# Where the first loads of each expert stage are kept, and when their buffers count as free

## The chip, the cores and the metric

The kernel runs on one core of a Trainium2 chip. The metric is device time in microseconds of one execution; the kernel before took 1384.84 us (median of 3 runs, 1384.63 to 1385.26). The profile is one further execution, taken by the hardware profiler.

## The reference

A two-layer decoder trunk over 256 tokens of width 2048, all in float32. Each layer ends in a mixture of 16 experts; that stage carries nearly all of the bytes.

```python
def hier_moe(x, w_grp, b_grp, w_rt, b_rt, w_gate, w_up, w_down):
    # xt: 256 x 2048; grp_logits, exp_logits from xt; top-1 group, top-2 experts inside it
    ...
    h = jax.nn.silu(jnp.einsum("td,edf->tef", xt, w_gate)) * jnp.einsum("td,edf->tef", xt, w_up)
    y = jnp.einsum("tef,efd->td", h * gate[:, :, None], w_down)
    return y.reshape(B, S, D)

def reference(x, ...):
    for i in range(DEPTH):                       # DEPTH = 2
        if i < N_A_LAYERS:                       # layer 0: pooling mixer
            h = h + pool_mixer(rmsnorm(h, norm_mix[i]), pool_w[i], pool_scale[i])
        else:                                    # layer 1: shared k, v and attention
            k, v = shared_kv(h, kv_norm, w_kv, k_norm)
            h = h + stick_breaking_layer(rmsnorm(h, norm_mix[i]), k, v, w_q[j], q_norm[j], w_o[j])
        h = h + hier_moe(rmsnorm(h, norm_ffn[i]), ...)
    return h
```

One expert has three matrices of 4 MB, so the 16 experts of a layer are 192 MB.

## The kernel before, in words

The work comes in this order: the pooling mixer of layer 0 (a projection with 4 weight loads), the router of layer 0, its 16 experts, the projections for keys, queries and values with the attention, the output projection (16 weight loads), the router of layer 1, its 16 experts.

**Loads.** Weights arrive in loads of 1 MB (128 partitions of 8 KB). In each expert stage we number them from 0 to 191: twelve to an expert, the first eight alternating gate and up, the last four down. SyncE (SP) issues all of them from one queue, in the order of its program, and an instruction that waits there holds back all that stand behind it. Expert stages are written in `moe(l)` of SP's program (its loads stand on L429 for the ring, L462 for the extra buffers, L476 and L444 in the loops, the latter two loads in one, L494 to L498 for the last two experts).

**Buffers.** A load goes to one of 12 slots of a ring, or, for the first four experts only (loads 0 to 47, `AHEAD`), to one of 5 extra buffers. The extra buffers lie over memory that the stage before has used: numbers 0 to 2 over the three buffers `ws` of the projection units, 3 and 4 over `xr`, the router's rows. Load m goes to an extra buffer when m % 17 is 12 or more: 12 to 16, 29 to 33, 46 and 47. The others take ring slots in turn. Load 12 waits until all projection units have been used (`unit_used`), load 15 until the router's matmuls are done (`route_mm`), both in the order of SP's queue.

**What a load waits for.** A ring slot is free when the load that stood in it has been read: by VectorE for projection weights (`unit_lo`), by TensorE for experts (`slot_read`, counted in loads, raised by 2 after each pair of gate and up loads and by 1 after each down load). So loads 17 to 28 wait for the reading of loads 0 to 11, loads 34 to 45 for 17 to 28, loads 48 to 59 for 34 to 45, and from load 60 on each waits for the load 12 before it.

**Projection units.** A projection load is cut in two units. ScalarE and VectorE split a unit's weights into two parts in one of three buffers (`ws`, unit u in buffer u % 3), and TensorE multiplies them with the activations `xs` (L1597). The output projection ends with unit 135, the mixer's with unit 7.

**Experts on TensorE.** For each expert, `pair(i)` runs four blocks of gate and up matmuls (L1789, each block reads two loads), gathers the next expert's tokens (L1678), turns the hidden rows, and runs four blocks of down matmuls (L1827, one load each). `loaded` says where a load lies and waits for its landing. `y_hi`, `silu_g`, `hid` and `hidT` (8 KB to 22 KB of the shared memory `arena`) are written only once the first expert's gate and up loads have been read; before that, this memory is part of `xs`.

Of the kernel before, what the change touches and what calls it, by code (L numbers as in the profile page):

```python
# [8 lines left out]
BF16 = mybir.dt.bfloat16  # L9
# [5 lines left out]
P = 128  # L15
SEQ = 256
D = 2048
NT = SEQ // P
# [11 lines left out]
CAP = 64  # L30
NPAIR = EXP // 2
NBLK = 4
BLK = D // NBLK
SLOTS = 12
PAIR_SLOTS = 2 * SLOTS
EXTRA = 5

WIDE = SLOTS + EXTRA
PEELED = 2
AHEAD = PEELED * PAIR_SLOTS  # L40
EXTRA_USES = [sum(1 for m in range(AHEAD) if m % WIDE == SLOTS + j) for j in range(EXTRA)]
MOE_SLOTS = NPAIR * PAIR_SLOTS - sum(EXTRA_USES)
UNIT_BUFS = 3
EPS = 1e-6
# [44 lines left out]
def build(nc, x, norm_mix, norm_ffn, pool_w, pool_scale, kv_norm, w_kv, k_norm, w_q, q_norm, w_o,  # L89
          w_grp, b_grp, w_rt, b_rt, w_gate, w_up, w_down, table, bands, out):  # L90
    with ExitStack() as ctx:
        def sb(name, shape, dt=F32):
            return ctx.enter_context(nc.sbuf_tensor(name, shape, dt))

        def sem(name):
            return ctx.enter_context(nc.semaphore(name))


        ring = sb("ring", [P, SLOTS, 2048])
# [20 lines left out]
        KB = 1024  # L120
# [3 lines left out]
        def at(offset, name, shape, dt=F32):  # L124

            return nc.alloc_sbuf_tensor_at(name, shape, dt, offset=ARENA + offset)
# [35 lines left out]
        silu_g = at(16 * KB, "silu_g", [CAP, FF])  # L162
        hid = at(18 * KB, "hid", [CAP, FF])
        hidT = at(20 * KB, "hidT", [P, 2, KF, CAP])
        pick = at(22 * KB, "pick", [P, NT, 2, CAP], BF16)
        logitsT = at(24 * KB, "logitsT", [P, SEQ])
        putT = at(25 * KB, "putT", [P, SEQ], F32R)
        lg = at(26 * KB, "lg", [P, NT, 20])
# [15 lines left out]
        route4 = at(29 * KB + 512, "route4", [P, 3, NT, 4])  # L184
        route1 = at(30 * KB, "route1", [P, 8, NT, 5])
        extra = at(32 * KB, "extra", [P, EXTRA, 2048])

        o_silu = at(8 * KB, "o_silu", [P, FF])
        o_hid = at(10 * KB, "o_hid", [P, FF])
# [20 lines left out]


        slot_loaded = [sem(f"slot_loaded{j}") for j in range(SLOTS)]
        extra_loaded = [sem(f"extra_loaded{j}") for j in range(EXTRA)]
        slot_read = sem("slot_read")
        x_loaded = [sem(f"x_loaded{t}") for t in range(NT)]
        table_loaded = sem("table_loaded")
# [18 lines left out]
        unit_used = sem("unit_used")  # L235
# [58 lines left out]
        UNIT_ATT = 2 * NG  # L294
        UNIT_O = UNIT_ATT + 2 * NG * SLOTS
# [24 lines left out]
        RING_OF = {}  # L320
        EXTRA_OF = {}
        for m in range(NPAIR * PAIR_SLOTS):
            if m < AHEAD and m % WIDE >= SLOTS:
                EXTRA_OF[m] = (m % WIDE - SLOTS, m // WIDE)
            else:
                RING_OF[m] = len(RING_OF)
        LOAD_OF = {r: m for m, r in RING_OF.items()}
# [50 lines left out]
        BAND_BANKS = (0, 1, 2, 3, 0, 1, 6, 7)  # L378
        TURN_AT = 11
        WS_EXTRA = 3  # L380
        MIX_BANKS = (4, 2)

        PUT_BANKS = ((4, 5), (2, 3), (4, 5), (6, 7))
# [38 lines left out]
        def _(sp):  # L422
# [25 lines left out]

            def moe(l):
                n0 = START_MOE[l]  # L450
                for m in range(AHEAD):
                    e, part = m // SLOTS, m % SLOTS
                    if m in EXTRA_OF:
                        j, use = EXTRA_OF[m]
                        if use:
                            sp.wait_ge(slot_read, NPAIR * PAIR_SLOTS * l + m - WIDE + 1)
                        elif j == 0:
                            sp.wait_ge(unit_used, (UNIT_ATT, UNIT_O + 8 * NBLK)[l])
                        elif j == WS_EXTRA:
                            sp.wait_ge(route_mm, 4 * l + 1)  # L460
                        row = extra[:, j, :]
                        sp.dma_start(row.rearrange("p (k c) -> p k c", k=4) if part < 8 else row,  # L462
                                     expert_load(l, e, part)).then_inc(extra_loaded[j], 16)
                    else:
                        n = n0 + RING_OF[m]
                        load(n, expert_load(l, e, part), ring_view(n, part))
# [539 lines left out]
        def _(dve):  # L1006
# [339 lines left out]
            def mixed_in(g, t):  # L1346
# [4 lines left out]
                else:  # L1351
                    dve.wait_ge(unit_used, 2 * g + 2)
                mixed = ps[:, MIX_BANKS[g % 2] + t, :]
                nc.vector.tensor_tensor(mixed, mixed, scale_row[:, g % 2, :], ALU.mult).then_inc(mixed_done, 1)  # L1354
# [229 lines left out]
        def _(pe):  # L1584
# [60 lines left out]
            def moe(l, between=None):  # L1645
# [65 lines left out]
                def loaded(i, b, m, loop=None):  # L1711

                    if isinstance(i, int) and i < PEELED:
                        nth = PAIR_SLOTS * i + SLOTS * b + m
                        if nth in EXTRA_OF:
                            j, use = EXTRA_OF[nth]
                            pe.wait_ge(extra_loaded[j], 16 * (EXTRA_USES[j] * l + use + 1))
                            return extra[:, j, :]
                        n = n0 + RING_OF[nth]
                        slot_in(pe, n)  # L1720
                    else:
                        first = i if loop is None else loop
                        n = n0 + RING_OF[AHEAD] + PAIR_SLOTS * (first - PEELED) + SLOTS * b + m
                        if n not in seconds:
                            if loop is None:
                                slot_in(pe, n)
                            else:
                                slot_in(pe, n, i - loop, PAIR_SLOTS)
                    return slot(n)
# [266 lines left out]
            def pool_units(g):  # L1996
# [5 lines left out]
                pe.wait_ge(xs_lo, 2 * g + 2)  # L2002
                unit(2 * g, (4 * g, 4 * g + 1), True, False, read, bank=MIX_BANKS[g % 2])
                unit(2 * g + 1, (4 * g + 2, 4 * g + 3), False, True, bank=MIX_BANKS[g % 2])

# [187 lines left out]
```

## Time and profile before

| | us |
|---|---|
| median of 3 runs | 1384.84 |
| profiled execution, first to last instruction (span) | 1384.6 |
| what the median has beyond the span | 0.2 |
| TensorE busy | 1344.2 (97%) |
| VectorE, ScalarE busy | 556.2 (40%), 412.7 (30%) |
| bytes moved | 481.80 MB, mean 348 GB/s |

Matmuls are pipelined and their ends are modelled, so TensorE's 97% doesn't say that it is what bounds the kernel. The page's second part gives the DMA rate in 40 slices of 34.6 us each; the expert stages are its slices with 420 GB/s or more.

### The profile page before, as it was taken

What the parts mean: (1) busy time and instruction counts of PE and PEld (TensorE: products, weight loads), DVE (VectorE), ACT (ScalarE), POOL (GpSimd) and SP (SyncE); (2) the same over time, 40 slices, a digit from 0 to 9 for tenths busy, and PEclk for the clock granted to TensorE, in tenths of its full rate; (3) what the DMA queues carried; (4) which work ended last, traced back from release to release, by engine and by line L of the source; (5) the groups of instructions that cost most, each with busy time, mean ns of one, the idle gap of its engine ahead of it and who ended that gap; (6) DMA issues with size and microseconds to landing.
All of it is one profiled execution on the core that took longest, in us unless ns stands there. A gap on an engine that the chain in (4) does not pass through costs nothing.

```text
span 1384.6 us, 21994 instructions
## 1 busy us (share of the span) xinstructions
PE 1344.2 (97%) x9081; PEld 763.4 (55%) x9081; DVE 556.2 (40%) x906; ACT 412.7 (30%) x636; POOL 42.2 (3%) x35
## 2 busy tenths in 40 slices
PE   9899999999999999999999999999999999999997
PEld 8644444443334458888888877764444444334443
DVE  5813222232222246566665665552322323222223
ACT  5611111111101136665656565531111111111112
POOL 1200000000000000000000000110000000000000
PEclk9999999999999999999999999999999999999999
DMA  9999999999999999644545444579999999999997
GB/s 361 406 421 421 419 421 421 426 427 428 428 428 423 421 394 384 209 157 156 179 141 193 152 152 152 183 263 421 420 421 421 421 426 428 427 428 428 424 420 269
DMA packets 86657, 481.80 MB, mean 348 GB/s; under 512 B 6462, under 2 KB 6672, under 8 KB 47412
## 3 DMA queue, kind: packets, MB, share of 16 engines
q1 hardware_dynamic: 85988, 477.50, 85.7%
q10 hardware_dynamic: 432, 2.65, 0.5%
q8 instruction: 60, 0.98, 0.3%
q0 software_dynamic: 160, 0.52, 0.1%
q14 instruction: 17, 0.14, 0.0%
HBM read 478.56 MB, written 2.10 MB: 347 GB/s over the span
## 4 chain that ended last, share of the span: by engine, by line
issue 53%; PE 34%; DMA 7%; DVE 3%; POOL 1%; ACT 1%; SPq 1%; POOLq 0%; ACTq 0%; DVEq 0%
PE ps L1789 13%; PE ps L1597 7%; DMA ring<-in_moe_w_up 6%; PE ps L1827 5%; PE ps L1678 2%; PE ps L1843 2%; PE ps L1754 1%; PE ps L1755 1%; POOL head_rs L625 1%; DMA bias_row<-in_moe_b_rt 1%; DVE ws L1024 1%; PE ps L1882 1%; PE ps L1816 0%; DVE ps L1354 0%; DVE resid L1357 0%
## 5 line engine op out<-in xcount | busy, mean ns | idle before, releaser
L1789 PE MATMUL ps<-ring,xg 128*64 128x512 f32 x1664 | 388.2, 608 | 19.8 <-DMA ring<-in_moe_w_up 15.4
L1597 PE MATMUL ps<-ws,xs 128*128 128x512 f32 x1632 | 383.8, 393 | 2.6 <-DVE ws L1027 1.1
L1597 PEld LDWEIGHTS ps<-ws,xs 128*128 128x128 f32 x1632 | 304.0, 189 | 70.9 <-DVE ws L1027 3.6
L1789 PEld LDWEIGHTS ps<-ring,xg 128*64 128x64 f32 x1664 | 123.0, 139 | 255.0 <-issue 254.7
L1827 PE MATMUL ps<-ring,hidT 128*64 128x512 f32 x832 | 184.6, 595 | 0.0
L1027 DVE SCALAR_TENSOR_TENSOR ws<-ring,vecs,ws 128x512 fp32r<-128x512 f32 x192 | 134.3, 747 | 87.5 <-ACT ws L646 87.5
L1221 DVE TENSOR_TENSOR y_lo<-ps,y_hi 64x512 fp32r<-64x512 f32 x112 | 77.1, 688 | 191.6 <-ACT y_hi L710 188.9
L646 ACT ACTIVATE ws<-ring,vecs 128x512 fp32r<-128x512 f32 x192 | 127.3, 715 | 83.1 <-PE ps L1597 83.0
L1201 DVE TENSOR_TENSOR resid<-resid,ps 128x512 f32<-128x512 f32 x112 | 72.0, 684 | 170.8 <-PE ps L1755 170.8
L701 ACT ACTIVATE silu_g<-ps,slot_scale 64x512 f32<-64x512 f32 x28 | 19.1, 684 | 402.3 <-PE ps L1789 402.3
L710 ACT ACTIVATE y_hi<-ps 64x512 fp32r<-64x512 f32 x112 | 66.3, 592 | 209.2 <-PE ps L1827 207.2
L1827 PEld LDWEIGHTS ps<-ring,hidT 128*64 128x64 f32 x832 | 57.4, 137 | 105.3 <-issue 103.9
L1678 PE MATMUL ps<-pick,parts 128*128 128x64 bf16 x2880 | 94.0, 193 | 0.0
L1209 DVE SCALAR_TENSOR_TENSOR hid<-ps,slot_scale,silu_g 64x512 f32<-64x512 f32 x28 | 21.1, 752 | 177.3 <-ACT silu_g L701 177.0
L1678 PEld LDWEIGHTS ps<-pick,parts 128*128 128x128 bf16 x2880 | 87.2, 98 | 2.4
L1024 DVE TENSOR_TENSOR ws<-ring,ws 128x1024 fp32r<-128x1024 f32 x40 | 50.2, 1258 | 40.3 <-ACT ws L643 40.3
L1843 PE MATMUL ps<-ring,xg 128*64 128x512 f32 x256 | 57.5, 596 | 0.0
L1126 DVE TENSOR_TENSOR xg<-ps,ffn_gain 128x512 f32<-128x512 f32 x60 | 40.9, 682 | 41.0 <-PE ps L1678 41.0
L643 ACT ACTIVATE ws<-ring 128x1024 fp32r<-128x1024 f32 x40 | 41.3, 1054 | 30.6 <-PE ps L1597 30.2
L1754 PE MATMUL ps<-y_hi,putT 128*128 128x512 f32 x112 | 50.2, 448 | 0.0
L1754 PEld LDWEIGHTS ps<-y_hi,putT 128*128 128x128 f32 x112 | 20.9, 187 | 48.0 <-issue 41.4
L1755 PE MATMUL ps<-y_lo,putT 128*128 128x512 f32 x112 | 44.6, 398 | 0.0
(199 smaller groups left out, 825.0 us busy)
## 6 DMA issues: line engine op xcount, KB each, us to landing
ring<-in_moe_w_gate SPq DMA_DIRECT2D x72, 1024.0 KB, 13.9
ring<-in_moe_w_up SPq DMA_DIRECT2D x72, 1024.0 KB, 14.7
ring<-in_moe_w_down SPq DMA_DIRECT2D x72, 1024.0 KB, 15.0
ring<-in_moe_w_gate SPq DMA_DIRECT2D x24, 2048.0 KB, 15.7
ring<-in_moe_w_up SPq DMA_DIRECT2D x24, 2048.0 KB, 20.1
ring<-in_moe_w_down SPq DMA_DIRECT2D x24, 2048.0 KB, 18.5
ring<-in_w_kv SPq DMA_DIRECT2D x32, 1024.0 KB, 5.7
ring<-in_w_q SPq DMA_DIRECT2D x16, 1024.0 KB, 5.4
```

The source lines that it names most:

```text
L646: last = nc.scalar.activation(dst[:, k, :], four(n)[:, 2 * h + k, :], ACT.Copy, scale=vecs[:, gain + k:gain + k + 1])
L710: nc.scalar.activation(y[CAP * b:CAP * b + CAP, c, :], ps[CAP * h:CAP * h + CAP, 2 + c // 2, :], ACT.Copy).then_inc(y_hi_done, 1)
L1024: nc.vector.tensor_tensor(ws[:, b, 1], src, ws[:, b, 0].bitcast(F32), ALU.subtract).then_inc(unit_lo, 1)
L1027: last = nc.vector.scalar_tensor_tensor(out=ws[:, b, 1, k, :], in0=src[:, k, :], scalar=vecs[:, gain + k:gain + k + 1], in1=ws[:, b, 0, k, ...
L1201: nc.vector.tensor_tensor(rb, rb, ps[:, 4 + t, :], ALU.add).then_inc(resid_added, 1)
L1221: nc.vector.tensor_tensor(y_lo[c][CAP * b:CAP * b + CAP, :], ps[CAP * h:CAP * h + CAP, 2 + c // 2, :], y_hi[CAP * b:CAP * b + CAP, c, :].b ...
L1597: last = mm(ps[:, bank + t, :], xs[:, px, k, cols], ws[:, b, pw, j, :], start=(first and j == 0 and n == 0), stop=(last_unit and j == 1 an ...
L1678: last = mm(ps[:, 6 + k // 8, (k % 8) * CAP:(k % 8 + 1) * CAP], parts[:, s, t, k * P:(k + 1) * P], pick[:, t, e, :], start=(s == 0 and t = ...
L1754: mm(ps[:, 4 + t, :], putT[:, t * P:(t + 1) * P], y_hi[:, c, :], start=True, stop=False)
L1789: last = mm(ps[CAP * h:CAP * h + CAP, b, :], xg[:, b, k, :], both[h][:, j, :], start=(k == 0), stop=(k == KD - 1))
L1827: last = mm(ps[CAP * h:CAP * h + CAP, 2 + c // 2, :], hidT[:, b, k, :], down[:, c * BLK:(c + 1) * BLK], start=(k == 0), stop=(k == KF - 1))
L1843: last = mm(ps[CAP * h:CAP * h + CAP, b, :], xg[:, b, k, :], both[h][:, j, :], start=(k == 0), stop=(k == KD - 1))
```

## The change

Seven loads instead of five go outside the ring at the start of each expert stage. Two new buffers `early` (1 MB each) lie at 8 KB to 24 KB of the arena, where `y_hi`, `silu_g`, `hid` and `hidT` come to stand later, and take loads 6 and 7 of the first expert, once in each layer. `pick` moves from 22 KB to 31 KB. The extra buffers over `ws` no longer wait for the last projection unit together: each waits for the last unit that used its own `ws` buffer, and they are taken in the order of these units (buffers 1, 2, 0). In layer 1 these are units 133, 134 and 135. Loads 6 and 7 wait for the last unit of all.

The table of places changes with it. The ring now takes loads 0 to 5 and 8 to 13, then 19 to 30, then 36 to 47; the extra buffers take 14 to 18, then 31 to 35. Loads 19 to 24 wait for the reading of loads 0 to 5, loads 25 to 47 for the load 17 before each, and from load 48 on each waits for the load 12 before it.

```diff
+EARLY = 2
...
-EXTRA_USES = [sum(1 for m in range(AHEAD) if m % WIDE == SLOTS + j) for j in range(EXTRA)]
+FIRST = WIDE + EARLY
+EARLY_LOADS = (6, 7)
+ROUND = [m for m in range(FIRST) if m not in EARLY_LOADS]
+BEFORE = {m: m - WIDE if m - FIRST >= WIDE else ROUND[m - FIRST] for m in range(FIRST, AHEAD)}
+
+def place_of(m):
+    while m in BEFORE:
+        m = BEFORE[m]
+    return ("early", EARLY_LOADS.index(m)) if m in EARLY_LOADS else ("ring", None) if m < SLOTS + EARLY else ("extra", m - SLOTS - EARLY)
+
+PLACES = {m: place_of(m) for m in range(AHEAD)}
+ISSUE_ORDER = [m for m in range(SLOTS + EARLY) if m not in EARLY_LOADS] + [14, 15, *EARLY_LOADS, 16, 17, 18] + list(range(FIRST, AHEAD))
...
-        pick = at(22 * KB, "pick", [P, NT, 2, CAP], BF16)
+        pick = at(31 * KB, "pick", [P, NT, 2, CAP], BF16)
+        early = at(8 * KB, "early", [P, EARLY, 2048])
...
-            if m < AHEAD and m % WIDE >= SLOTS:
-                EXTRA_OF[m] = (m % WIDE - SLOTS, m // WIDE)
+            if m < AHEAD and PLACES[m][0] != "ring":
+                kind, j = PLACES[m]
+                EXTRA_OF[m] = (EXTRA + j, 0) if kind == "early" else (j, int(m in BEFORE))
...
+        EXTRA_BUFS = [extra[:, j, :] for j in (1, 2, 0, 3, 4)] + [early[:, j, :] for j in range(EARLY)]
+        LAST_UNITS = (UNIT_ATT, UNIT_O + 8 * NBLK)
+        def last_use(l, b):
+            return max(u for u in range(LAST_UNITS[l]) if u % UNIT_BUFS == b) + 1
...
-                for m in range(AHEAD):
+                for m in ISSUE_ORDER:
...
                         if use:
-                            sp.wait_ge(slot_read, NPAIR * PAIR_SLOTS * l + m - WIDE + 1)
-                        elif j == 0:
-                            sp.wait_ge(unit_used, (UNIT_ATT, UNIT_O + 8 * NBLK)[l])
-                        elif j == WS_EXTRA:
+                            sp.wait_ge(slot_read, NPAIR * PAIR_SLOTS * l + BEFORE[m] + 1)
+                        elif j < WS_EXTRA:
+                            sp.wait_ge(unit_used, last_use(l, (1, 2, 0)[j]))
+                        elif j < EXTRA:
                             sp.wait_ge(route_mm, 4 * l + 1)
+                        else:
+                            sp.wait_ge(unit_used, LAST_UNITS[l])
```

SP's queue at the start of the expert stage of layer 0, before: loads 6 to 16 and load 17 (`ring` and `extra` name the buffers).

```order
L429 DMA ring<-in_moe_w_gate 128x2048
L429 DMA ring<-in_moe_w_up 128x2048
L429 DMA ring<-in_moe_w_down 128x2048 [waits unit_lo] x4
L462 DMA extra<-in_moe_w_gate 128x2048 [waits unit_used]
L462 DMA extra<-in_moe_w_up 128x2048
L462 DMA extra<-in_moe_w_gate 128x2048
L462 DMA extra<-in_moe_w_up 128x2048 [waits route_mm]
L462 DMA extra<-in_moe_w_gate 128x2048
L429 DMA ring<-in_moe_w_up 128x2048 [waits slot_read]
```

The same place now, from load 10 on: loads 10 to 15, 6 and 7, 16 to 19.

```order
L455 DMA ring<-in_moe_w_down 128x2048 [waits unit_lo] x2
L455 DMA ring<-in_moe_w_gate 128x2048 [waits unit_lo]
L455 DMA ring<-in_moe_w_up 128x2048 [waits unit_lo]
L490 DMA extra<-in_moe_w_gate 128x2048 [waits unit_used]
L490 DMA extra<-in_moe_w_up 128x2048 [waits unit_used]
L490 DMA early<-in_moe_w_gate 128x2048 [waits unit_used]
L490 DMA early<-in_moe_w_up 128x2048 [waits unit_used]
L490 DMA extra<-in_moe_w_gate 128x2048 [waits unit_used]
L490 DMA extra<-in_moe_w_up 128x2048 [waits route_mm]
L490 DMA extra<-in_moe_w_gate 128x2048 [waits route_mm]
L455 DMA ring<-in_moe_w_up 128x2048 [waits slot_read]
```

Loads 6 and 7 have moved behind 14 and 15, and seven loads stand between the ring's first round and the first load that waits for a reading (now 19, before 17).

SP's queue farther on in the same stage, before: loads 42 to 51, the last ones of the third and fourth experts' buffers and the first of the fifth.

```order
L429 DMA ring<-in_moe_w_gate 128x2048 [waits slot_read]
L429 DMA ring<-in_moe_w_up 128x2048 [waits slot_read]
L429 DMA ring<-in_moe_w_down 128x2048 [waits slot_read] x2
L462 DMA extra<-in_moe_w_down 128x2048 [waits slot_read] x2
L429 DMA ring<-in_moe_w_gate 128x2048 [waits slot_read]
L429 DMA ring<-in_moe_w_up 128x2048 [waits slot_read]
```

The same place now: loads 42 to 49.

```order
L455 DMA ring<-in_moe_w_gate 128x2048 [waits slot_read]
L455 DMA ring<-in_moe_w_up 128x2048 [waits slot_read]
L455 DMA ring<-in_moe_w_down 128x2048 [waits slot_read] x4
L455 DMA ring<-in_moe_w_gate 128x2048 [waits slot_read]
L455 DMA ring<-in_moe_w_up 128x2048 [waits slot_read]
```

Loads 46 and 47 have moved from extra buffers into the ring, so that the ring's next twelve loads (48 to 59) take the slots of loads 36 to 47 and no longer those of 34 to 45.

## Rows read from the trace of the kernel before

**Rows 1.** The page's second part: GB/s in 40 slices of the span.
```profile
GB/s 361 406 421 421 419 421 421 426 427 428 428 428 423 421 394 384 209 157 156 179 141 193 152 152 152 183 263 421 420 421 421 421 426 428 427 428 428 424 420 269
```
**Rows 2.** Windows: stretch, length, busy of each engine, TensorE's clock, DMA share, GB/s.
```profile
60.00:70.00 10.00, 9.03 (x97) 4.90 (x97) 6.60 (x35) 2.91 (x7) 1.43 (x2) 1.00 0.95 369
150.00:200.00 50.00, 50.00 (x398) 22.04 (x396) 13.81 (x24) 6.48 (x12) 0.00 (x0) 1.00 1.01 420
1000.00:1100.00 100.00, 100.00 (x734) 42.13 (x734) 26.85 (x45) 13.61 (x25) 0.00 (x0) 1.00 1.01 421
```
**Rows 3.** Timeline of TensorE: start, length, instruction; in brackets the idle time before it.
```profile
278.67 0.65 PE L1789 MATMUL ps<-ring,xg 128*64 128x512 f32 x2 [1.96 <-DMA ring<-in_moe_w_up]
...
501.87 0.44 PE L1895 MATMUL ps<-ring,hidT 128*64 128x256 f32 x2 [0.60 <-DMA ring<-in_moe_w_down]
...
1143.39 1.12 PE L1789 MATMUL ps<-ring,xg 128*64 128x512 f32 x2 [2.74 <-DMA ring<-in_moe_w_up]
...
1299.95 1.12 PE L1789 MATMUL ps<-ring,xg 128*64 128x512 f32 x2 [2.10 <-issue]
```
**Rows 4.** Timeline of SP's issues in layer 1, around the router.
```profile
902.74 9.87 SPq L429 DMA_DIRECT2D ring<-in_moe_w_down  x3
918.08 0.33 SPq L462 DMA_DIRECT2D extra<-in_moe_w_gate  x1
...
921.74 0.43 SPq L462 DMA_DIRECT2D extra<-in_moe_w_gate  x1
...
931.48 0.43 SPq L429 DMA_DIRECT2D ring<-in_moe_w_gate  x1
...
948.84 0.33 SPq L429 DMA_DIRECT2D ring<-in_moe_w_up  x1
```
**Rows 5.** Timeline of TensorE: the last units of the output projection.
```profile
906.90 11.15 PE L1597 MATMUL ps<-ws,xs 128*128 128x512 f32 x48
```
**Rows 6.** SP's L429 from 846 to 913 us: issue to landing of single loads.
```profile
DMA to landing us min/median/max: 4.9/5.2/6.4
```
**Rows 7.** SP's L462, the two issues at 918.08 and 918.45 us: issue to landing.
```profile
DMA to landing us min/median/max: 5.1/6.7/8.2
```
**Rows 8.** SP's L429, the issue at 931.48 us (load 18, layer 1).
```profile
DMA to landing us min/median/max: 8.6/8.6/8.6
```
**Rows 9.** SP's L429, the issue at 948.84 us (load 25, layer 1).
```profile
DMA to landing us min/median/max: 9.2/9.2/9.2
```
**Rows 10.** Timeline of SP's issues in layer 0: loads 46 and 47, then 48 and 50.
```profile
127.73 4.68 SPq L462 DMA_DIRECT2D extra<-in_moe_w_down  x2
142.43 0.33 SPq L429 DMA_DIRECT2D ring<-in_moe_w_gate  x1
...
147.58 0.33 SPq L429 DMA_DIRECT2D ring<-in_moe_w_gate  x1
```
**Rows 11.** The same in layer 1.
```profile
991.66 4.68 SPq L462 DMA_DIRECT2D extra<-in_moe_w_down  x2
1006.37 0.33 SPq L429 DMA_DIRECT2D ring<-in_moe_w_gate  x1
...
1011.51 0.33 SPq L429 DMA_DIRECT2D ring<-in_moe_w_gate  x1
```
**Rows 12.** SP's L429, the issue at 142.43 us (load 48, layer 0).
```profile
DMA to landing us min/median/max: 8.4/8.4/8.4
```
**Rows 13.** SP's L429, the issue at 1006.37 us (load 48, layer 1).
```profile
DMA to landing us min/median/max: 8.8/8.8/8.8
```
**Rows 14.** SP's L462, the issue at 55.27 us (load 15, layer 0).
```profile
DMA to landing us min/median/max: 12.1/12.1/12.1
```
**Rows 15.** Timeline of TensorE: the first expert's fourth gate and up block, in each layer.
```profile
75.54 3.63 PE L1789 MATMUL ps<-ring,xg 128*64 128x512 f32 x15
...
939.49 3.63 PE L1789 MATMUL ps<-ring,xg 128*64 128x512 f32 x15
```

**Rows 16.** SP's L444, the issue at 1279.63 us (two loads of layer 1 in one).
```profile
DMA to landing us min/median/max: 20.2/20.2/20.2
```

More of the change, by code:

```diff
@@ L40 @@
 AHEAD = PEELED * PAIR_SLOTS
-EXTRA_USES = [sum(1 for m in range(AHEAD) if m % WIDE == SLOTS + j) for j in range(EXTRA)]
+FIRST = WIDE + EARLY
[7 more added lines that the diff above has]
+PLACES = {m: place_of(m) for m in range(AHEAD)}
+EXTRA_USES = [sum(1 for m in range(AHEAD) if PLACES[m] == ("extra", j)) for j in range(EXTRA)] + [1] * EARLY
+ISSUE_ORDER = [m for m in range(SLOTS + EARLY) if m not in EARLY_LOADS] + [14, 15, *EARLY_LOADS, 16, 17, 18] + list(range(FIRST, AHEAD))
 MOE_SLOTS = NPAIR * PAIR_SLOTS - sum(EXTRA_USES)
@@ L212, in build @@
         slot_loaded = [sem(f"slot_loaded{j}") for j in range(SLOTS)]
-        extra_loaded = [sem(f"extra_loaded{j}") for j in range(EXTRA)]
+        extra_loaded = [sem(f"extra_loaded{j}") for j in range(EXTRA + EARLY)]
         slot_read = sem("slot_read")
@@ L455, in moe @@
                         if use:
-                            sp.wait_ge(slot_read, NPAIR * PAIR_SLOTS * l + m - WIDE + 1)
-                        elif j == 0:
-                            sp.wait_ge(unit_used, (UNIT_ATT, UNIT_O + 8 * NBLK)[l])
-                        elif j == WS_EXTRA:
+                            sp.wait_ge(slot_read, NPAIR * PAIR_SLOTS * l + BEFORE[m] + 1)
+                        elif j < WS_EXTRA:
+                            sp.wait_ge(unit_used, last_use(l, (1, 2, 0)[j]))
+                        elif j < EXTRA:
                             sp.wait_ge(route_mm, 4 * l + 1)
-                        row = extra[:, j, :]
+                        else:
+                            sp.wait_ge(unit_used, LAST_UNITS[l])
+                        row = EXTRA_BUFS[j]
                         sp.dma_start(row.rearrange("p (k c) -> p k c", k=4) if part < 8 else row,
@@ L1717, in loaded @@
                             pe.wait_ge(extra_loaded[j], 16 * (EXTRA_USES[j] * l + use + 1))
-                            return extra[:, j, :]
+                            return EXTRA_BUFS[j]
                         n = n0 + RING_OF[nth]
```

## The prediction, made before the changed kernel ran

> **What bounds the kernel now.** I read the page's slices first, then windows, then the waits of TensorE, then SP's issues one by one. The slices show two long stretches at 420 GB/s and more, the expert stages, and between them the attention at 141 to 209 GB/s in most slices [rows 1]. Inside an expert stage the DMA share is 1.01 at 420 and 421 GB/s [rows 2]: the DMA engines never rest there, and a load of 1.0486 MB takes 1.0486 / 421 = 2.49 us. TensorE waits for a landing at 501.87 at the end of layer 0, and at 1143.39 in layer 1 [rows 3]. Its last long gap there, at 1299.95, is put down to "issue", but the two loads of that block land at 1279.63 + 20.2 = 1299.8 [rows 16], so it is a landing too. An expert stage therefore ends when its bytes have landed, plus a fixed tail, and a DMA that is a microsecond late in the stage makes the whole kernel a microsecond late.
>
> The beginning of a stage is different. TensorE's first wait for a landing in layer 0 comes at 278.67, in layer 1 at 1143.39 [rows 3]. Up to there it runs through a stock of landed loads at its own speed, and it is the reading that frees buffers. So over the first experts the question is whether a buffer is free by the time the DMA engines need it. What the reader is to see: the time at which load m is *read* is fixed in that stretch, whatever the DMA does.
>
> **The change, part by part.** No instruction is added on TensorE, VectorE or ScalarE, and SP issues the same 192 loads a stage; `pick` only lies elsewhere. I cost these at nothing: no engine does more, so no cover is needed. What changes is when SP may issue.
>
> *Earlier release in layer 1.* The last ring load of the first round is issued at 902.74 + 9.87 - 0.33 = 912.28, then nothing until 918.08, when the last projection unit is done [rows 4]. Unit 133 has been used by 906.90 and unit 134 halfway through the 11.15 us that follow, at 912.5 [rows 5]. So loads 14 and 15 go out right behind the last ring load. In layer 0 load 14 waits for unit 7, the last one, as load 12 did, so nothing moves there. The waits added for loads 15, 6, 7 and 16 hold back only each other and loads 17 and 18, which wait for the router's matmuls, later still.
>
> *Two more buffers.* In layer 1 the last ring load lands at 912.28 + 5.2 (the median of twelve loads that met an empty queue [rows 6]) = 917.5. Seven loads follow without a gap, since the last of them is issued by 921.74 as it is now: 917.5 + 7 x 2.49 = 934.9 for load 18. Before, load 18 lands at 931.48 + 8.6 = 940.1 [rows 4, 8]: 5.2 us sooner. Load 25 takes load 8's slot in both kernels, issued at 948.84 [rows 4]. It lands at 958.0 before [rows 9]; now the queue would have it at 934.9 + 7 x 2.49 = 952.3, but the issue allows 948.84 + 5.2 = 954.0. So 4.0 us are left. In layer 0 the DMA is near its rate already: 369 instead of 420 GB/s from 60 to 70 us [rows 2] is (420 - 369) / 420 x 10 = 1.2 us to be filled, and no more.
>
> *What is late next: load 48.* This is the part that decides. Before, loads 46 and 47 go to extra buffers, and load 48 takes the slot of load 34, a down load of the third expert: issued at 142.43 in layer 0 and 1006.37 in layer 1 [rows 10, 11]. It lands 8.4 and 8.8 us later, at 150.8 and 1015.2 [rows 12, 13]. Of these 8.4 and 8.8 a load that meets an empty queue needs 5.2, so the issue has 3.2 and 3.6 us in hand. Now loads 46 and 47 lie in the ring, and load 48 takes the slot of load 36, the first gate load of the fourth expert. That block is read when load 50 is issued now: 147.58 and 1011.51 [rows 10, 11]. This time is TensorE's own (no wait for a landing before 278.67 and 1143.39), so it stays.
>
> Layer 1: the DMA engines finish load 47 at 954.0 + 22 x 2.49 = 1008.8, ahead of the issue, and stand empty. Load 48 lands at 1011.51 + 5.2 = 1016.7, against 1015.2: 1.5 us late. Layer 0: 147.58 + 5.2 = 152.8 against 150.8: 2.0 us late. The sooner landings of the first loads are gone by then, however many there were: what load 48 waits for doesn't depend on them. From load 48 on the queue holds (load 60 waits for load 48's reading before and after), the DMA engines run at their rate, and lost time isn't given back. Sum: 2.0 + 1.5 = 3.5 us later.
>
> The bounds are those of the restart. The twelve loads onto an empty queue took 4.9 to 6.4 us [rows 6]: with 4.9 the sum is 147.58 + 4.9 - 150.8 + 1011.51 + 4.9 - 1015.2 = 2.9, with 6.4 it is 5.9. The second of two loads issued together onto an empty queue landed at 918.45 + 8.2 = 926.7, 3.5 us behind the first's 918.08 + 5.1 [rows 7], 1.0 more than 2.49; loads 48 and 49 go out together now, so that is up to 2.0 more, inside the upper bound with 5.2 (5.5). I take 5.2, the median, and no extra, because it is the value of twelve cases against one.
>
> The Trainium skill has another price for it: "DMA: Bandwidth & Descriptors", section "Anatomy of one DMA", fits a DMA (on the software queue) as about 2.0 us plus its bytes at 436 GB/s, which would be an estimated 4.4 us here, a sum of 1.9 us and a time of 1386.7; none of the twelve loads was that quick.
>
> The profiled span is 1384.6 and the median 0.2 above it; the difference of 3.5 us goes onto the median: 1384.84 + 3.5 = 1388.3.
>
> **Rivals.**
>
> *The head start lasts (faster).* The mechanism: TensorE reads the fourth expert's first block sooner than now, because its pace over the first experts hangs on landings after all. Then the slot of load 36 is free when the queue needs it and the 4.0 us of layer 1 and up to 1.2 of layer 0 are kept: 5.2 us, 1379.6. It decides from the point at which load 36 is read by 1008.8 - 2.7 = 1006.1 (5.2 less 2.49 being the delay from issue to the first byte). For it: the head start itself is sure, and the DMA bounds the stage. Against it: no wait for a landing in either stage before 278.67 and 1143.39 [rows 3].
>
> The Trainium skill's "DMA: Bandwidth & Descriptors", section "Rules for kernel authors", speaks for it: issue a DMA early and wait for it late, and its fixed cost is overlapped; the issue at 918.08 that meets an empty queue agrees.
>
> *The delay at load 48 is smaller (within).* If load 48 follows its issue by 4.9 us, the shortest of the twelve, and TensorE frees the slot half a microsecond sooner in each layer, 3.5 - 2 x 0.3 - 2 x 0.5 = 1.9 us are left: 1386.7. For it: the two delays are small differences of larger numbers. Against it: nothing that the trace shows lets TensorE be sooner there.
>
> *Loads 6 and 7 come too late (slower).* They now follow 14 and 15. In layer 0 load 7 comes fourth behind the first round, where load 15 lands now, at 55.27 + 12.1 = 67.4 [rows 14], and the block that reads it begins at 75.54 [rows 15], 8 us later. In layer 1 it lands at 934.9 - 3 x 2.49 = 927.4 and is read at 939.49. Only if they were more than 8 us late would the first expert stall and everything behind it, load 36 too; a stall of 2 us would make 1390.3.
>
> *The change doesn't do what it says.* Loads 14 and 15 stand behind the last ring load in SP's queue, so their release cannot act before 912.28. If they don't get out early even then, load 48 still decides, and the time is that of the forecast.
>
> **How the numbers follow.** Less than 0.2%, 2.8 us, can't be told from no change. Forecast (load 48 waits, 1387.7 to 1390.7, likeliest 1388.3): 0.70, of which some 0.06 fall under 2.8 us by the scatter of the runs. Smaller delay: 0.14. Head start lasts: 0.10. Late loads 6 and 7: 0.06. So faster 0.10, same 0.14 + 0.06 = 0.20, slower 0.64 + 0.06 = 0.70. The range of 8 in 10 takes in the forecast's own and the smaller delay: 1386.2 to 1390.8.
>
> **What would show it.** Right: SP's issue of load 48 at the time at which load 50's was, a landing 5 us behind it, a dent in the GB/s around 1009 to 1014 and, smaller, around 147 to 150 us; load 18 of layer 1 landing 5 us sooner against the stage's start; no wait of TensorE for a landing in the first four experts. Wrong: a queue that is still full when load 48 is issued, or a fourth expert read sooner than now against the stage's start.

## The result and the profile after

The changed kernel takes 1389.96 us (median of 6 runs, 1388.50 to 1390.31) against 1385.05 (6 runs, 1384.09 to 1387.13). The ratio of the two is 1.0032 (95% interval [1.0021, 1.0042]), which is 4.4 us more [2.9, 5.8]. The profiled execution took 1390.02 us, and its span is 1387.9, 3.3 us more than the span of before.

The page of the changed kernel, second part, GB/s in 40 slices of 34.7 us; it answers to [rows 1].

```profile
GB/s 355 419 421 421 377 421 422 426 425 428 430 426 425 420 396 387 210 167 154 181 133 193 159 152 152 183 310 391 421 370 421 421 425 427 428 429 427 424 420 288
```

Three slices that ran at 419 to 421 before now have a dent: the fifth (139 to 174 us, 377), the 28th (937 to 972 us, 391) and the 30th (1006 to 1041 us, 370). The 27th (902 to 937 us) moved more than before, 310 against 263. So bytes went ahead at the start of layer 1, and the DMA engines paused twice behind that, and once in layer 0.

SP's issues in the changed kernel at the start of layer 1 (start, length, line, transfer); they answer to [rows 4].

```profile
914.67 0.33 SPq L455 DMA_DIRECT2D ring<-in_moe_w_up  x1
915.04 0.43 SPq L490 DMA_DIRECT2D extra<-in_moe_w_gate  x1
917.76 0.33 SPq L490 DMA_DIRECT2D extra<-in_moe_w_up  x1
920.48 0.33 SPq L490 DMA_DIRECT2D early<-in_moe_w_gate  x1
...
924.14 0.52 SPq L490 DMA_DIRECT2D extra<-in_moe_w_gate  x1
...
951.24 0.33 SPq L455 DMA_DIRECT2D ring<-in_moe_w_up  x1
```

Load 14 goes out 0.37 us behind the last ring load, where load 12 had to wait 5.8 us before. The row at 924.14 is load 18, the one at 951.24 load 25. What they took from issue to landing, load 18 first; this answers to [rows 8, 9].

```profile
DMA to landing us min/median/max: 14.1/14.1/14.1
...
DMA to landing us min/median/max: 6.6/6.6/6.6
```

Now the place at which the prediction put the loss. SP's issues of loads 48 and 49, first in layer 0, then in layer 1, with the down loads before them in layer 1; they answer to [rows 10, 11].

```profile
147.72 0.33 SPq L455 DMA_DIRECT2D ring<-in_moe_w_gate  x1
148.09 0.43 SPq L455 DMA_DIRECT2D ring<-in_moe_w_up  x1
...
993.70 5.05 SPq L455 DMA_DIRECT2D ring<-in_moe_w_down  x3
...
1013.92 0.33 SPq L455 DMA_DIRECT2D ring<-in_moe_w_gate  x1
1014.29 0.43 SPq L455 DMA_DIRECT2D ring<-in_moe_w_up  x1
```

And the landings of the two loads 48, in the same order [rows 12, 13 before].

```profile
DMA to landing us min/median/max: 5.0/5.0/5.0
...
DMA to landing us min/median/max: 5.2/5.2/5.2
```

Load 48 is issued 5.3 us later than before in layer 0, and it lands in 5.0 us instead of 8.4: it met an empty or all but empty queue (load 47 landed 0.5 us before its issue in layer 1, 0.7 us behind it in layer 0). The windows show how empty (stretch, length, busy of PE, PEld, DVE, ACT and POOL, TensorE's clock, DMA share, GB/s).

```profile
146.00:148.00 2.00, 2.00 (x12) 0.64 (x10) 1.70 (x3) 0.71 (x2) 0.00 (x0) 1.00 0.14 57
148.00:150.00 2.00, 2.00 (x12) 0.66 (x10) 0.00 (x0) 0.00 (x0) 0.00 (x0) 1.00 0.58 160
150.00:152.00 2.00, 2.00 (x12) 0.72 (x10) 0.00 (x0) 0.00 (x0) 0.00 (x0) 1.00 1.01 426
...
1010.00:1012.00 2.00, 2.00 (x14) 0.58 (x10) 0.86 (x2) 1.46 (x3) 0.00 (x0) 1.00 0.57 238
1012.00:1014.00 2.00, 2.00 (x12) 0.71 (x10) 1.90 (x3) 0.91 (x2) 0.00 (x0) 1.00 0.05 20
1014.00:1016.00 2.00, 2.00 (x12) 0.72 (x10) 0.00 (x0) 0.00 (x0) 0.00 (x0) 1.00 0.52 119
1016.00:1018.00 2.00, 2.00 (x13) 0.58 (x9) 0.00 (x0) 0.00 (x0) 0.00 (x0) 1.00 0.96 401
```

TensorE is busy for the whole of every row while the DMA share falls to 0.14 and to 0.05. TensorE is not held up here; it is the loads that are held up by TensorE's reading. The bill comes at the end of the stage. That this reading hangs on no landing is seen in its timeline: the changed kernel's first block of layer 1, and its first wait for a landing after it (answers to [rows 3]).

```profile
929.83 3.65 PE L1817 MATMUL ps<-ring,xg 128*64 128x512 f32 x16
...
1147.27 3.68 PE L1817 MATMUL ps<-ring,xg 128*64 128x512 f32 x8 [4.23 <-DMA ring<-in_moe_w_up]
```

Layer 1's first block stands at 929.83, and TensorE waits for no landing until 1147.27. Before, it began at 927.43 and the wait at 1143.39 was 2.74 us.

**One table for all kernels.** A trace is cut at a few landings. "First block" is the start of the first expert's first gate and up block; in layer 1 all times are counted from it, so that what happens ahead of the stage drops out.

| kernel (as named below) | L0 first block | L0 load 48 lands | L0 last load lands | to L1 first block | L1 load 48 lands | L1 last load lands | span |
|---|---|---|---|---|---|---|---|
| before | 63.47 | 150.86 | 507.37 | 420.05 | 87.77 | 443.94 | 1384.6 |
| before again | 62.70 | 150.98 | 507.63 | 419.46 | 88.07 | 444.17 | 1384.2 |
| changed | 63.61 | 152.77 | 509.14 | 420.68 | 89.29 | 445.58 | 1387.9 |
| changed again | 62.64 | 152.06 | 508.53 | 420.39 | 89.16 | 445.24 | 1388.3 |
| 1: 46, 47 extra | 62.04 | 150.81 | 507.28 | 419.55 | 85.96 | 443.13 | 1382.8 |
| 2: before, 46, 47 ring | 61.85 | 153.00 | 508.90 | 420.34 | 91.68 | 448.08 | 1389.8 |
| 3: release only | 62.09 | 151.02 | 507.69 | 419.66 | 87.47 | 443.62 | 1383.2 |
| 4: early only | 64.05 | 150.88 | 507.26 | 419.55 | 86.39 | 442.65 | 1382.0 |
| 5: before, wait 36 | 61.97 | 151.19 | 507.56 | 420.05 | 89.26 | 445.41 | 1385.1 |
| 5 again | 61.71 | 150.89 | 507.18 | 421.87 | 89.48 | 445.52 | 1386.6 |
| 6: before, wait 38 | 62.67 | 155.32 | 511.65 | 420.11 | 92.63 | 448.67 | 1394.8 |
| 7: 1 with wait 36 | 61.95 | 151.21 | 507.41 | 420.39 | 89.14 | 445.24 | 1385.7 |
| changed, late block | 63.87 | 153.06 | 509.31 | 421.42 | 89.38 | 445.39 | 1390.3 |
| 1, late block | 64.87 | 150.51 | 507.11 | 423.95 | 86.10 | 442.38 | 1386.3 |

Between the two pairs of before and changed, load 48 of layer 1 is 1.5 and 1.1 us late, and the last load 1.6 and 1.1. In layer 0 it is 1.9 and 1.1, and the last load 1.8 and 0.9. Time lost at load 48 is hardly given back.

### The profile page after: what moved, and what is told of

The parts are those of the page before. It is cut to its first block, busy times and chain, and to the rows that moved or that the text cites. A ratio compares the mean times of both kernels' runs of the same rounds, so it can differ in the third digit from the quotient of the medians.

```text
span 1387.9 us, 21994 instructions
## 1 busy us (share of the span) xinstructions
PE 1345.0 (97%) x9081; PEld 763.8 (55%) x9081; DVE 556.2 (40%) x906; ACT 412.4 (30%) x636; POOL 42.3 (3%) x35
## 4 chain that ended last, share of the span: by engine, by line
issue 53%; PE 33%; DMA 8%; DVE 3%; POOL 1%; ACT 1%; SPq 0%; POOLq 0%; ACTq 0%; DVEq 0%
PE ps L1817 12%; PE ps L1625 7%; DMA ring<-in_moe_w_up 6%; PE ps L1855 5%; PE ps L1706 2%; DMA ring<-in_moe_w_down 2%; PE ps L1871 1%; PE ps L1782 1%; POOL head_rs L653 1%; PE ps L1783 1%; DVE ws L1052 1%; DMA resid<-in_x 1%; PE ps L1844 0%; PE ps L1923 0%; DVE ps L1382 0%
```

## The experiments

**Theory: the reading of load 36 gates load 48.** Its rivals: the two new buffers or the release order cost time by themselves; or loads 6 and 7 come late. The first four kernels share a chip and 27 runs of before (median 1384.57).

*1. Loads 46 and 47 back in extra buffers.* With everything else of the change, loads 48 and 49 then take the slots of loads 29 and 30, and load 50 that of load 36, as before.

```diff
+BEFORE.update({46: 31, 47: 32})
...
+        uses = [0] * EXTRA
...
-                EXTRA_OF[m] = (EXTRA + j, 0) if kind == "early" else (j, int(m in BEFORE))
+                EXTRA_OF[m] = (EXTRA + j, 0) if kind == "early" else (j, uses[j])
+                if kind == "extra":
+                    uses[j] += 1
```

> The changed kernel, but loads 46 and 47 go to extra buffers again (a third use of the two that held loads 31 and 32). Load 48 then takes the ring slot of load 29, and loads 50 to 59 wait for the load 14 before each. Theory (the loss is load 48's wait for the reading of load 36): load 48 is issued with load 47 and lands 2.5 us behind it in both layers, the head start of some 1 us in layer 0 and 2 us in layer 1 is kept to the end, so about 3 us less than the kernel before (1382) and about 7 less than the changed one. Rival 1 (the early loads, their order or the moved buffers cost the time at the start of a stage): it stays near 1389. Rival 2 (a head start is worth nothing, something else sets the pace): as before, 1385.

Measured: 1384.07 us, ratio 0.9996 [0.9987, 1.0005]. The loss is gone, so neither the two new buffers nor the release nor the places of loads 6 and 7 make it. SP's issues of loads 46 to 48 in this kernel, in layer 1, and of load 50:

```profile
995.42 7.24 SPq L494 DMA_DIRECT2D extra<-in_moe_w_down  x2
1002.70 0.43 SPq L459 DMA_DIRECT2D ring<-in_moe_w_gate  x1
...
1010.91 0.33 SPq L459 DMA_DIRECT2D ring<-in_moe_w_gate  x1
```

And its windows at the place where the changed kernel stands still:

```profile
146.00:148.00 2.00, 2.00 (x12) 0.66 (x10) 0.19 (x1) 0.00 (x0) 0.00 (x0) 1.00 1.01 414
...
1010.00:1012.00 2.00, 2.00 (x14) 0.58 (x9) 0.92 (x2) 0.00 (x0) 0.00 (x0) 1.00 1.01 422
1012.00:1014.00 2.00, 2.00 (x12) 0.71 (x10) 0.00 (x0) 0.00 (x0) 0.00 (x0) 1.00 0.99 397
```

Load 48 is out right behind load 47, 8.2 us ahead of the load that needs load 36 read, and the DMA share stays at 0.99 to 1.01. But the gain that was expected (1382) failed to show. At the end of layer 1 0.8 to 1.0 us of the head start is left in the trace, less than the runs can tell.

*2. The kernel before, with loads 46 and 47 in the ring.* The same switch without the change.

```diff
-EXTRA_USES = [sum(1 for m in range(AHEAD) if m % WIDE == SLOTS + j) for j in range(EXTRA)]
+EXTRA_USES = [sum(1 for m in range(AHEAD - 2) if m % WIDE == SLOTS + j) for j in range(EXTRA)]
...
-            if m < AHEAD and m % WIDE >= SLOTS:
+            if m < AHEAD - 2 and m % WIDE >= SLOTS:
```

> The kernel before, with loads 46 and 47 in the ring instead of extra buffers, and nothing else: no early loads, no earlier release. Theory: load 46 waits for the reading of load 34 (issued near 1006.4 in layer 1), load 48 for that of load 36 (147.6 and 1011.5); load 48 lands near 152.8 and 1016.7, 2.0 and 1.5 us late, so about 3.5 us slower than before, the same as the changed kernel (1388 to 1389). Rival 1: as before, 1385, since the early loads are gone. Rival 2: as before.

Measured: 1391.92, ratio 1.0051 [1.0037, 1.0065]: slower, as the theory has it, but by 7 us, twice what it gave. SP's issues of loads 46 and 47 (in one row) and 48 in layer 1:

```profile
1008.18 2.04 SPq L429 DMA_DIRECT2D ring<-in_moe_w_down  x2
1013.33 0.33 SPq L429 DMA_DIRECT2D ring<-in_moe_w_gate  x1
```

From issue to landing, loads 46, 47 and 48:

```profile
DMA to landing us min/median/max: 5.1/5.1/5.1
...
DMA to landing us min/median/max: 7.4/7.4/7.4
...
DMA to landing us min/median/max: 7.6/7.6/7.6
```

Here loads 46 and 47 wait for their slots too, and are issued one by one onto a nearly empty queue at 1008.18, 1009.90 and 1013.33. They land at 1013.3, 1017.3 and 1020.9: 4.0 and 3.6 us apart, not 2.49. That puts load 48 at 91.68, 2.4 us beyond what its own wait makes (89.2 to 89.3 in the changed kernel). The theory's place holds; it had no price for three loads in a row that each wait for a slot.

*3. The earlier release alone,* in the kernel before.

```diff
+        EXTRA_BUFS = [extra[:, j, :] for j in (1, 2, 0, 3, 4)]
...
-                        elif j == 0:
-                            sp.wait_ge(unit_used, (UNIT_ATT, UNIT_O + 8 * NBLK)[l])
+                        elif j < WS_EXTRA:
+                            sp.wait_ge(unit_used, last_use(l, (1, 2, 0)[j]))
```

> The kernel before, with the extra buffers over ws given free one by one in the order 1, 2, 0, and nothing else. Theory: in layer 0 nothing moves (load 12 still waits for the last unit); in layer 1 loads 12 and 13 go out at 912.7 to 915 instead of 918, the five loads are done by 930, load 17 lands 5.2 us after its issue at 931.1 instead of 6.6, so 1 to 1.4 us sooner from there to the end: 1383.7. Rival 1, if it is the release that costs: slower than before. Rival 2: 1385.

Measured: 1385.16, ratio 1.0001 [0.9992, 1.0010]. Load 18 lands 11.3 us after the first block, not 12.7, and at the end of layer 1 0.3 to 0.6 us is left. The gain of 1 to 1.4 us that was expected doesn't show in the runs.

*4. The two early buffers alone:* kernel 1 with one line put back.

```diff
-                            sp.wait_ge(unit_used, last_use(l, (1, 2, 0)[j]))
+                            sp.wait_ge(unit_used, LAST_UNITS[l])
```

> The first experiment with all ws buffers waiting for the last unit again: early loads 6 and 7, loads 46 and 47 in extra buffers, no release one by one. Theory: layer 0 as in the first experiment (about 1 us gained); in layer 1 seven loads go out at 918 to 922, load 18 lands near 938.1 to 939.1 instead of 940.1, so 1 to 2 us gained there: 1382 to 1383, at most 1 us behind the first experiment. Rival 1, if it is the early loads that cost: slower than before. Rival 2: 1385.

Measured: 1385.04, ratio 1.0002 [0.9992, 1.0012]. The last load of layer 1 lands 1.3 to 1.5 us sooner after the first block, and the runs don't show it: 1382 to 1383 was expected. Neither half of the change has a cost or a gain that the runs can tell (their intervals end at 1.0010 and 1.0012, 1.4 and 1.7 us).

**The wait by itself.** If the theory is right, one line must make the loss in the kernel before, and one more step of reading must make it larger. The next three ran on another chip, beside 11 runs of before (1385.14).

*5. The kernel before, with load 48 held until load 36 is read.* The line stands ahead of the loop that issues load 48.

```diff
+                sp.wait_ge(slot_read, NPAIR * PAIR_SLOTS * l + 36 + 1)
```

> The kernel before with one line more: SP waits for the reading of load 36 before it issues load 48 (in place of load 34's). Buffers, order and early releases are those of before. Theory: load 48 is issued 84.1 us after the first expert block's start in both layers, as in the changed kernel, and lands 5.2 us behind, 2.0 and 1.5 us late: 3.5 us slower than before in all (1388), nearly the whole of what the changed kernel lost. Rival 3 (what costs is the restart of a queue that ran empty, seen in the second experiment as 3.6 to 4.1 us between landings in place of 2.49): 1 to 2 us more in each layer, 1390 to 1392. Rival 1 (the early loads cost): as before.

Measured: 1390.33, ratio 1.0041 [1.0028, 1.0054], 5.7 us more. One line, no new buffer and no moved load, and the loss of the change is there. Two windows of it:

```profile
146.00:148.00 2.00, 2.00 (x12) 0.58 (x10) 0.12 (x1) 0.00 (x0) 0.00 (x0) 1.00 0.52 107
...
1010.00:1012.00 2.00, 2.00 (x12) 0.66 (x10) 1.67 (x3) 0.69 (x2) 0.00 (x0) 1.00 0.36 152
```

The pauses stand where the changed kernel has them, and they are smaller: in layer 1 this kernel has no head start to lose, in layer 0 its first block began 1.6 us earlier (61.97 against 63.61), so that load 36 was read earlier. The time lies over the theory's 1388 and in the range of rival 3 (1390 to 1392), the price of a restarted queue. The trace doesn't bear rival 3 out: loads 48, 49 and 50 of layer 1 land 89.26, 91.75 and 94.22 us after the first block, 2.5 us apart, as in a full queue. Where the rest of the 5.7 us lies this trace doesn't show.

*6. The same with load 38,* one block farther.

```diff
+                sp.wait_ge(slot_read, NPAIR * PAIR_SLOTS * l + 38 + 1)
```

> The same line with load 38 in place of 36: the suspected wait is made 3.44 us longer in each layer. Theory: load 48 lands 5.4 and 4.9 us later than before, 10.4 us slower in all (1395), that is 6.9 more than with load 36. If lost time were made good later in the stage, it would be less than that; if the queue's restart has a price of its own, it is paid once here as with load 36, and the difference between the two stays 6.9.

Measured: 1397.23, ratio 1.0090 [1.0074, 1.0107], 6.9 us over kernel 5. A wait that ends one block later (some 3.65 us) costs about one block in each layer: load 48 lands 3.4 us later after the first block in layer 1 and 4.1 us later in layer 0, where the first block itself began 0.7 later.

*7. Kernel 1 with the line of kernel 5.*

```diff
+                sp.wait_ge(slot_read, NPAIR * PAIR_SLOTS * l + 36 + 1)
```

> The first experiment (the changed kernel with loads 46 and 47 in extra buffers) with the same line, the wait for load 36 before load 48. Theory: the changed kernel's time comes back, 1388.5 to 1390, though 46 and 47 lie in extra buffers; some 5 us more than the first experiment, since the head start of layer 1 (load 47 landed 83.5 us after the first block's start, load 48 could at 86.0) is thrown away too. Rival (it was the place of loads 46 and 47, not the wait): as the first experiment, 1384.

Measured: 1390.83, ratio 1.0043 [1.0030, 1.0056]. Loads 46 and 47 are in extra buffers here, as before the change, and the loss is back. Its window in layer 1:

```profile
1010.00:1012.00 2.00, 2.00 (x12) 0.69 (x10) 1.87 (x3) 0.88 (x2) 0.00 (x0) 1.00 0.08 33
```

The head start of kernel 1 (load 48 at 85.96) ends in a longer pause (0.08 against 0.36 in kernel 5) and the same landing: 89.14 and 89.26. That is the theory's claim in one pair: what comes ahead of the wait is lost at the wait.

**How large is the loss?** The runs give 4.4 us (changed), 5.7 (kernel 5) and 6.0 (kernel 7) for the wait on load 36, the traces at the two ends of stages 2.0 and 3.4 in the changed kernel, less in kernel 5. The runs that follow look into this.

*Before again, changed again.* One more profile of each.

> The kernel before, profiled once more. The trace that the prediction rests on has a span of 1384.6 us, and the experiments' spans stand 1.7 to 2.0 us under their own times, so that trace may belong to an execution of about 1386.5, over the median. Expected: a span of 1382.5 to 1383.5, load 48 landing at the same distance from the first block's start within 0.5 us in layer 1 (87.8), and the difference in places where single loads land 1 to 1.5 us late.

> The changed kernel, profiled once more. The first expert block of layer 0 began between 61.9 and 64.1 us after the span's start in the traces so far, and weights stream from the start on at the DMA engines' rate, so the later this block, the later load 48's slot is free against the stream. Expected: load 48 of layer 0 lands 89.2 us after that block's start whatever it is, load 48 of layer 1 89.3 after its own; the span is 1386.5 with a block at 62 and 1388 with one at 63.6.

Measured: 1386.33 with a span of 1384.2, and 1390.37 with a span of 1388.3. Both spans missed what was expected: the first lies 0.7 us over its range, the second 1.2 us over what the two points given make of a block at 62.64 (1387.1). Load 48 came within 0.5 us of what was expected. The rows "again" of the table show why layer 0 varies: the first block began at 62.64 in the changed kernel and load 48 landed at 62.64 + 89.42.

*5 again.*

> The kernel before with the wait for load 36, profiled once more: its profiled execution (span 1385.1, first block at 61.97) was 3 us quicker than its four others (1388.2 to 1389.2). Theory: the others had a later first block; with one at 63.5 to 64 the span is 1387 to 1388. Rival 3: the block is as early as in the first profile and the span still 1388, then something that neither the first block nor load 48 shows makes the difference.

Measured: 1388.74, span 1386.6. The first block of layer 0 stood at 61.71, earlier than in the first trace, and layer 0 lost nothing; yet the execution was 1.4 us longer than the first. The 1.8 us more lie between the layers (421.87 against 420.05). A late first block is not what made this execution slower (more under "The end of a stage").

*The first block of layer 0 held back* by 68 more filler matmuls ahead of it (34 rounds of two), in the changed kernel and in kernel 1.

```diff
-                keep_clock(WARM_ROUTE)
+                keep_clock(WARM_ROUTE + 34 * (l == 0))
```

> The changed kernel with 68 more of the small matmuls that TensorE runs while it waits for the router of layer 0 (they compute nothing that is used), so that the first expert block of layer 0 begins about 2.5 us later. Layer 1 is left alone. Theory: load 48 waits for TensorE, so the delay goes through to the end in full: 2.5 us more than the changed kernel, 1392.5. Rival (the stage is bound by the stream from the start, a late block is caught up): less than 1 us more.

> The first experiment (loads 46 and 47 in extra buffers) with the same late router in layer 0. Theory: load 48 no longer waits, and load 19 has 5 us in hand; only load 25, which waits for the reading of load 8, has none, and loses up to 1.5 us: 0.5 to 1.5 us more than the first experiment, 1384.6 to 1385.6, and 7 us less than the changed kernel with the late router.

Measured: 1391.01, ratio 1.0040 [1.0025, 1.0056], and 1386.55, ratio 1.0009 [1.0000, 1.0017]. TensorE in the changed kernel with the fillers, the fillers and then the first block:

```profile
55.69 5.74 PE L1671 MATMUL ps<-counters 128*128 128x128 bf16 x100
...
63.87 1.51 PE L1817 MATMUL ps<-ring,xg 128*64 128x512 f32 x6
```

The fillers moved the first block by 0.3 to 1.2 us only, not by 2.5, so the first run decides little. The second says more: its first block came 2.8 us later than in kernel 1 (64.87 against 62.04), and the last load of layer 0 landed at 507.11 against 507.28. Without the wait on load 36 the loads don't care when the first block begins; with it, load 48 of the changed kernel came at 153.06, 89.2 us after a first block at 63.87. But the time does care: 1386.55 lies over the 1384.6 to 1385.6 that were expected, and 4.4 us more stand between the layers (423.95 against 419.55).

**The end of a stage.** Most of what lies between a layer's last landing and the next block doesn't move. From ScalarE's last copy of `last_y_hi` (the last expert's output) in layer 0 to the first block of layer 1 it is 416.7 to 416.9 us in all fourteen traces. What scatters, from 2.7 to 7.1 us, is the time from the last landing to that copy, and it goes with the time at which TensorE comes to the last loads. In kernel 1 TensorE still waits for a landing 2.7 us before the last one; with the late block its only wait there is for VectorE:

```profile
504.61 1.95 PE L1927 MATMUL ps<-ring,hidT 128*64 128x256 f32 x16 [0.59 <-DMA ring<-in_moe_w_down]
...
507.63 0.50 PE L1797 MATMUL ps<-last_y_hi,last_putT 128*128 128x512 f32 x1 [1.03 <-DVE last_y_lo L1282]
```

Four traces have TensorE's last wait for a landing in layer 0 at 2.7 us before the last landing, and "to L1 first block" is 419.5 to 419.7 there. Seven have it at 5.3 to 5.5 us before (420.1 to 420.7), and three have none in the last 15 us ("5 again" and the two with the late block: 421.4 to 424.0). There the bytes had landed and TensorE was late, so TensorE ended the stage.

One difference between "5 again" and the first trace of kernel 5 is the clock. In both TensorE waits until loads 162 and 163 have landed (at 437.0 and 436.8 us), for 1.17 us in the first trace and for 2.34 us in "5 again". Windows of the two, in that order:

```profile
434.00:444.00 10.00, 8.83 (x44) 3.24 (x40) 0.00 (x0) 0.00 (x0) 0.00 (x0) 1.00 0.99 423
...
434.00:444.00 10.00, 7.66 (x30) 2.49 (x28) 0.00 (x0) 0.00 (x0) 0.00 (x0) 0.83 1.00 425
```

The granted clock behind that wait is 1.00 (2.4 GHz) in the first and 0.83 in the second, that is, a third of the 10 us at 1.2 GHz. In the first trace TensorE comes to the last loads early enough to wait for one (0.64 us, 5.3 us before the last landing), in the second it doesn't. No run varies the clock alone, so how much of the lateness is the clock's is not shown.

## Why the prediction was right, point by point

**The bound held over the first experts, and not quite at the end.** TensorE's reading over the first experts hangs on no landing: SP issues load 48 84.1 us after the first block, and in the six traces of kernels that hold load 48 for load 36's reading (changed twice, 5 twice, 7, and changed with the late block), load 48 lands 89.1 to 89.5 us after the first block, in both layers, all twelve times. But the step "when its bytes have landed, plus a fixed tail" doesn't hold to the microsecond: the tail of layer 0 varies by 4.3 us from trace to trace with TensorE's arrival at the last loads ("The end of a stage").

**The earlier release** did what the step said for load 14, out at 915.04, right behind the last ring load. Load 15 came 2.7 us later, at 917.76, not right behind; load 13 landed at 919.83, so the queue was not empty in between.

**The head start was smaller than forecast, and it didn't matter.** Load 18 lands 8.4 us after the first block against 12.7: 4.3 sooner, not 5.2 (one landing on the way came 3.5 us behind the one before, not 2.49). Load 25 needed 6.6 us from issue to landing instead of 5.2 and was 2.7 sooner, not 4.0. Load 47 lands 83.6 after the first block against 85.3: 1.7 sooner, not 3.9. In layer 0 there was none of the 1.2 us: load 47 lands at 148.40, before at 148.38, although the dent of [rows 2] is not there. The same window of the changed kernel, and then of kernel 5, which starts layer 0 as the kernel before does:

```profile
60.00:70.00 10.00, 8.90 (x95) 4.91 (x97) 6.72 (x35) 3.02 (x7) 1.56 (x2) 1.00 1.01 419
...
60.00:70.00 10.00, 9.57 (x115) 5.12 (x116) 5.36 (x30) 1.70 (x3) 0.00 (x1) 1.00 1.02 421
```

The dent of 369 GB/s belonged to the execution that the prediction read. Kernel 5 runs at 421 there without the change, the kernel before once more at 404, and load 47 lands at 147.7 to 148.6 in every trace but that of kernel 2. So there was little to fill.

**Load 48** went as forecast. Layer 0: issue 147.72 for 147.58, landing 5.05 us later for 5.2, 1.9 us late for 2.0. Layer 1: 5.20 us for 5.2, 1.5 us late for 1.5. The Trainium skill, "DMA: Bandwidth & Descriptors", section "Anatomy of one DMA", has a fit for the software queue that would make an estimated 4.4 us here; the two loads, on SP's queue, took 5.05 and 5.20, so it doesn't agree, and the measurement decides.

**The head start was lost at load 48:** in layer 1 the stream is 1.7 us ahead at load 47 and 1.5 us behind at load 48. The Trainium skill, "DMA: Bandwidth & Descriptors", section "Rules for kernel authors", says to issue a DMA early. The trace agrees for the loads that found a free buffer (load 18 landed 4.3 us sooner), and shows that from load 48 on the reading of the slot sets the time.

**The sum was a little small.** The difference forecast, 3.5 us, lies in the measured 2.9 to 5.8. The time forecast, 1388.3, is 1.7 us under 1389.96. Of this 0.2 us is the base (1384.84, and 1385.05 with three runs more). The rest is the sum: the medians differ by 4.9 us, not 3.5. The two delays at load 48 were sized right (1.9 and 1.5 us in the first pair of traces). What the sum put at nothing is the tail, which it called fixed: in the two pairs the stretch from the last landing of layer 0 to the first block of layer 1 is 0.6 and 0.9 us longer with the change, and what follows the last landing of layer 1 is 0.7 us shorter and 1.2 us longer. One sentence of the prediction sets two things beside each other that don't belong together, a span of 1384.6 and a median 0.2 above it: every run that lists both has its span 1.7 to 2.2 us under its own time (1387.9 and 1390.02; 1384.2 and 1386.33), so the trace belongs to an execution of an estimated 1386.6. The forecast doesn't suffer from it, since it adds a difference to the median.

**Layer 0's 2.0 us was a draw.** It came from a trace in which the first block stood at 63.47. The stream itself brings load 48 at 150.5 to 151.0 in the six traces that don't hold it, whose first block begins between 62.0 and 64.9, while a load 48 that waits for load 36 lands some 89.2 us after that block (61.7 to 63.9 in the traces that wait). So load 48 of layer 0 is late by 61.7 + 89.2 - 150.9 = 0 to 63.9 + 89.2 - 150.9 = 2.2 us by the execution. This dependence the prediction didn't see.

**Open.** The last landings of the two stages are late by 3.4 us in sum in the first pair of traces and by 2.0 in the second. With the stretch between the layers and the tail the spans differ by 3.3 and 4.1 us, both inside the runs' 4.4 [2.9, 5.8]. Of kernel 5 the traces show 0.9 to 1.7 us at the last landings and the runs 5.7; its two traced executions (1387.30 and 1388.74) were quicker than its median. Where the microseconds between and behind the stages lie is shown: at TensorE's arrival at the last loads in layer 0, and in what follows the last landing in layer 1 (12.0 to 14.4 us). Whether the wait on load 36 makes TensorE late there, by its clock or otherwise, is not shown. For it: of the eight traces with a later wait before load 48 all have 420.05 us or more between the layers, of the six others five have 420.05 or less. Against it: the sixth, kernel 1 with the late block, has the most of all, 423.95.

**The rivals.** "The head start lasts" needed the fourth expert read sooner; kernels 5 and 7 show that nothing ahead of the wait moves it. "Loads 6 and 7 too late" fell with kernel 1, which has them at the same place. "The delay is smaller" is half true of single executions (1.1 and 1.1 us in the second pair), not of the median, and not for its own reasons: load 48 took 5.3 and 5.1 us from issue to landing there, and the slot came free at the same 84.1 us.

## What to carry to other kernels

A prefetch (a load issued before it is needed) that runs ahead is worth what the tightest buffer wait behind it leaves. For each load, count how many loads back its buffer was read, at the switch from one buffer scheme to the next as well: here load 48 fell from 14 loads back to 12, and seven buffers instead of five became a loss of 4.4 us. Compare the time at which a buffer is read with the time at which the stream needs it; 3.2 and 3.6 us in hand was all there was [rows 10 to 13].

## What was not expected of the hardware

Loads 46, 47 and 48 of kernel 2, issued 1.7 and 3.4 us apart onto a nearly empty queue, land 4.0 and 3.6 us apart, though the DMA share stands at 0.89 and 0.97; its windows in layer 1:

```profile
1012.00:1014.00 2.00, 2.00 (x13) 0.59 (x10) 1.34 (x2) 0.35 (x1) 0.00 (x0) 1.00 0.89 307
1014.00:1016.00 2.00, 2.00 (x12) 0.70 (x10) 0.00 (x0) 0.00 (x0) 0.00 (x0) 1.00 0.97 360
```

A share near 1 at 307 and 360 GB/s is not the stream's 421: the share of busy DMA engines hides a queue that runs on one or two loads. And a dent in the GB/s is not the loss: the slice with 370 lacks (421 - 370) / 421 x 34.7 = 4.2 us of bytes, the slice before it in layer 1 (391) lacks 2.5, and layer 1 ended 1.6 us late; most of the rest had been moved ahead of time (the 27th slice has 47 GB/s more, 47 / 421 x 34.7 = 3.9 us of bytes).
